# State space gates, heads and second norms: rows as rounded part and rest, spread by one fp32r product each

### Which function is being tuned?

```python
xbc = silu(causal_depthwise_conv(xbc, ssd_conv_w, ssd_conv_b))
dt = softplus(dt_raw + ssd_dt_bias)                # 16 heads
a = -exp(ssd_a_log)
# per chunk: acum = cumsum(dt * a); seg = acum[s] - acum[t]
lmat = exp(where(tril, seg, -inf))
cb = einsum("bsgn,btgn->bgst", cc, bc)
y_diag = einsum("bgst,bgrst,btgrp->bsgrp", cb, lmat, xc)
...
y = (y + ssd_d * xs) * silu(z)
yg = yg * rsqrt(mean(yg * yg, -1) + EPS)           # 4 groups of 256
dq = partial_rope(rms_norm(dq, dil_q_norm_w), positions)   # 12 heads of 64
dk = partial_rope(rms_norm(dk, dil_k_norm_w), positions)   # 12 heads of 64
mqn = rms_norm(mq, mem_q_norm_w)                   # 4 heads of 192
```

### What does the change do?

In the gates stage the 16 rows are made in four copies, on 64 partitions, by weights that are repeated first. A row r then lies on partition r and again on partition r + 32. The first copy is rounded to fp32r, and in the second copy the rounded value is taken off; a fixed fp32r table with ones on partitions r and r + 32 spreads both with one product. In the second norms all three sets of sums go into one bank, over 128 partitions and in copies, and share one scaling, root and reciprocal; the result is split into rounded part and rest in the same way. The tables are wider for it, and the prologue makes the fp32r copy of the selecting table. The diff, cut to its core:

```diff
+SSD_ROW, MEM_ROW = 24, 28
+COPY = 32
...
-    cols["pick"] = np.broadcast_to(t[:, 0:31] == 15, (P, 31))
...
+    u = np.arange(COPY - 1 + P)[None, :]
+    cols["pick"] = np.broadcast_to((u == COPY - 1) | (u == 2 * COPY - 1), (P, u.shape[1]))
+    u = np.arange(COPY - 2 + P)[None, :]
+    cols["pick64"] = (u == COPY - 2 + s // 64) | (u == 2 * COPY - 2 + s // 64)
+    cols["select"] = (s // 64 == t[:, 0:2 * COPY] // COPY) & (s % COPY == t[:, 0:2 * COPY] % COPY)
...
+    cols["part"] = np.where(s % COPY < SSD_ROW, 1 / 64, np.where(s % COPY < MEM_ROW, 1 / (2 * P), 1 / MD))
...
+                dve.tensor_copy(k.select[:], table_of(k, "select")).then_inc(selects, 1)
...
+        weights = k.sb("weights_ssd", [P, KC, ROWS], ctx=ctx)
...
-                    mm = pe.matmul(k.ps[0:n, 0, 0:T], w[:, c, 0:n], k.h[:, c], start=(c == 0), stop=(c == KC - 1))
+                    if c % 4 == 0:
+                        pe.wait_ge(repeated, c // 4 + 1)
+                    mm = pe.matmul(k.ps[0:ROWS, 0, 0:T], weights[:, c], k.h[:, c], start=(c == 0), stop=(c == KC - 1))
...
+                for c in (0, 4):
+                    dve.tensor_copy(weights[:, c:c + 4].rearrange("p c (r h) -> p c r h", h=n),
+                                    w[:, c:c + 4].unsqueeze(2).to_broadcast([P, 4, ROWS // n, n])).then_inc(repeated, 1)
...
-                link(dve.tensor_scalar(z[:], sp_[:], k.nega[0:n, ia:ia + 1], None, ALU.mult))
-                dve.tensor_tensor_scan(g[0:n], one[:], z[:], 0.0, ALU.mult, ALU.add).then_inc(sums, 1)
+                link(dve.tensor_scalar(z[:], sp_[:], k.nega[:, ia:ia + 1], None, ALU.mult))
+                dve.tensor_tensor_scan(g[0:ROWS], one[:], z[:], 0.0, ALU.mult, ALU.add).then_inc(sums, 1)
+                dve.wait_ge(high, 1)
+                low_rows(dve, parts, g).then_inc(low, 1)
...
                 act.activation(sp_[:], sp_[:], ACT.Ln, bias=1.0).then_inc(logged, 1)
+                act.wait_ge(cleared, 1)
+                act.wait_ge(sums, 1)
+                act.activation(parts[:], g[:], ACT.Copy).then_inc(high, 1)
...
 def spread_rows(k, rows):
 
     return lambda b: k.ident[0:rows, b:b + 1].to_broadcast([rows, P])
+
+
+def spread_row(k, b):
+
+    return k.select[:, b:b + 1].to_broadcast([P, P])
+
+
+def low_rows(dve, parts, rows, p0=0):
+
+    lo = slice(p0 + COPY, p0 + 2 * COPY)
+    return dve.tensor_tensor(parts[lo], rows[lo], parts[lo].bitcast(F32), ALU.subtract)
...
                         pe.wait_ge(placed, 3 * (h - 1))
-                    pe.matmul(k.ps[:, h % 2, 0:T], k.ident[:, h:h + 1].to_broadcast([P, P]), g[:], start=True, stop=True).then_inc(spread, 1)
+                    pe.matmul(k.ps[:, h % 2, 0:T], spread_row(k, h), parts[:], start=True, stop=True).then_inc(spread, 1)
...
-                pool.memset(rs[:], 1.0).then_inc(cleared, 1)
-                pool.tensor_copy(pairs_dil[:], col_bc(k.ident[:, DIL:DIL + 24], 64)).then_inc(paired, 1)
-                pool.tensor_copy(pairs_mem[:], col_bc(k.ident[:, MEM:MEM + MH], 64)).then_inc(paired, 1)
+                pool.tensor_copy(pairs_dil[:], col_bc(k.select[:, 0:SSD_ROW].bitcast(F32), 64)).then_inc(paired, 1)
...
                     act.activation(wm[:, e:e + 1], k.col("mem_q", 1, 1), ACT.Copy, scale=half_mask(k, e)).then_inc(halved, 1)
-                act.wait_ge(mean, 3)
-                act.activation(rs[0:MEM + MH], rs[0:MEM + MH], ACT.Sqrt).then_inc(root, 1)
+                act.wait_ge(mean, 1)
+                act.activation(rs[:], rs[:], ACT.Sqrt).then_inc(root, 1)
                 act.wait_ge(angled, 1)
                 act.activation(sn[:], sn[:], ACT.Sin).then_inc(sined, 1)
                 act.activation(cs[:], cs[:], ACT.Sin).then_inc(sined, 1)
+                act.wait_ge(inverse, 1)
+                act.activation(rs_parts[:], rs[:], ACT.Copy).then_inc(high, 1)
                 act.wait_ge(queries_made, 1)
                 for h in range(DILH):
                     act.activation(queries[:, h], k.proj[:, DQ0 + h // 2], ACT.Copy, scale=half_mask(k, h % 2)).then_inc(parted, 1)
                 act.wait_ge(ssd_spread, SSG)
                 act.activation(ssd_gain[:], place_rows(k.ps, P)[:, 4:8], ACT.Copy).then_inc(ssd_done, 1)
 
+            pick_one = pick_rows(k, P)
+
+            def pick_pair(row):
+                return k.pick64[:, COPY - 2 - row:COPY - 2 - row + P]
...
+                pe.matmul(k.ps[:, 7, 0:T], k.ones[0:1, :], posf, start=True, stop=True).then_inc(positions, 1)
                 for b in range(12):
                     pe.wait_ge(dil_squared, b // 2 + 1)
-                    mm = pe.matmul(k.ps[DIL:DIL + 24, 0, 0:T], k.pick64[:, 22 - 2 * b:46 - 2 * b], sq_dil[:, b], start=(b == 0), stop=(b == 11))
-                mm.then_inc(dil_summed, 1)
+                    pe.matmul(k.ps[:, 0, 0:T], pick_pair(2 * b), sq_dil[:, b], start=(b == 0), stop=False)
                 for b in range(8):
                     pe.wait_ge(ssd_squared, b // 2 + 1)
-                    mm = pe.matmul(k.ps[SSD:SSD + SSG, 1, 0:T], k.pick[:, 15 - b // 2:15 - b // 2 + SSG], sq_ssd[:, b], start=(b == 0), stop=(b == 7))
-                mm.then_inc(ssd_summed, 1)
+                    pe.matmul(k.ps[:, 0, 0:T], pick_one(SSD_ROW + b // 2), sq_ssd[:, b], start=False, stop=False)
                 for b in range(6):
                     pe.wait_ge(mem_squared, b // 2 + 1)
                     h, two = heads(b)
-                    select = k.pick64[:, 22 - h:22 - h + MH] if two else k.pick[:, 15 - h:15 - h + MH]
-                    mm = pe.matmul(k.ps[MEM:MEM + MH, 2, 0:T], select, sq_mem[:, b], start=(b == 0), stop=(b == 5))
-                mm.then_inc(mem_summed, 1)
+                    mm = pe.matmul(k.ps[:, 0, 0:T], (pick_pair if two else pick_one)(MEM_ROW + h), sq_mem[:, b], start=False, stop=(b == 5))
+                mm.then_inc(summed, 1)
...
                 pe.wait_ge(paired, 2)
-                pe.wait_ge(inverse, 1)
+                pe.wait_ge(high, 1)
+                pe.wait_ge(low, 1)
                 for i in range(6):
                     for e in range(2):
                         b = 2 * i + e
-                        mm = pe.matmul(k.ps[:, 1 + i, e * T:e * T + T], pairs_dil[:, 2 * b:2 * b + 2].rearrange("p h n -> p (h n)"), rs[:],
+                        mm = pe.matmul(k.ps[:, 1 + i, e * T:e * T + T], pairs_dil[:, 2 * b:2 * b + 2].rearrange("p h n -> p (h n)"), rs_parts[:],
                                        start=True, stop=True)
...
                 for g in range(SSG):
-                    pe.matmul(half(k.ps, 4 + g), k.ident[:, SSD + g:SSD + g + 1].to_broadcast([P, P]), rs[:], start=True, stop=True).then_inc(ssd_spread, 1)
+                    pe.matmul(half(k.ps, 4 + g), spread_row(k, SSD_ROW + g), rs_parts[:], start=True, stop=True).then_inc(ssd_spread, 1)
...
-                dve.wait_ge(cleared, 1)
-                for r0, n, bank, summed, count in ((DIL, 24, 0, dil_summed, 64), (SSD, SSG, 1, ssd_summed, 2 * P), (MEM, MH, 2, mem_summed, MD)):
-                    dve.wait_ge(summed, 1)
-                    dve.tensor_scalar(rs[r0:r0 + n], k.ps[r0:r0 + n, bank, 0:T], 1.0 / count, EPS, ALU.mult, ALU.add).then_inc(mean, 1)
+                dve.wait_ge(summed, 1)
+                dve.tensor_scalar(rs[:], k.ps[:, 0, 0:T], k.part, EPS, ALU.mult, ALU.add).then_inc(mean, 1)
                 link(dve.tensor_scalar(sn[:], ang[:], PI_MAX, -PI_MAX, ALU.min, ALU.max))
                 link(dve.tensor_scalar(cs[:], ang[:], float(np.pi / 2), None, ALU.add))
                 link(dve.tensor_scalar(turn[:], cs[:], float(np.pi), TWO_PI, ALU.is_gt, ALU.mult))
                 link(dve.tensor_tensor(cs[:], cs[:], turn[:], ALU.subtract))
                 dve.tensor_scalar(cs[:], cs[:], PI_MAX, -PI_MAX, ALU.min, ALU.max).then_inc(angled, 1)
                 dve.wait_ge(root, 1)
-                dve.reciprocal(rs[0:MEM + MH], rs[0:MEM + MH]).then_inc(inverse, 1)
+                dve.reciprocal(rs[:], rs[:]).then_inc(inverse, 1)
+                dve.wait_ge(high, 1)
+                low_rows(dve, rs_parts, rs).then_inc(low, 1)
```

More of the change, by code:

```diff
@@ L95, in constants @@
     cols["inv"] = invc
-    cols["pick"] = np.broadcast_to(t[:, 0:31] == 15, (P, 31))
-    cols["pick64"] = (t[:, 0:46] == 22 + s // 64)
-    cols["qk_scale"] = np.where(s < 8, P, 1)
-    cols["qk_eps"] = np.where(s < 8, EPS * P, EPS)
+    u = np.arange(COPY - 1 + P)[None, :]
[3 more added lines that the diff above has]
+    cols["select"] = (s // 64 == t[:, 0:2 * COPY] // COPY) & (s % COPY == t[:, 0:2 * COPY] % COPY)
+    cols["qk_scale"] = np.where(s % COPY < 8, P, 1)
+    cols["part"] = np.where(s % COPY < SSD_ROW, 1 / 64, np.where(s % COPY < MEM_ROW, 1 / (2 * P), 1 / MD))
+    cols["qk_eps"] = np.where(s % COPY < 8, EPS * P, EPS)
     main = np.concatenate([np.asarray(v, np.float32) for v in cols.values()], axis=1)
@@ L557, in _, with table_of @@
                     extra.finish(dve)
+def table_of(k, name):
+    at, width = constants()[1][name]
```

(91 more changed lines are left out.)

### Where does the old version spend its time?

How to read it: one execution, slowest core, us unless ns; L and a number is a source line. 1 busy time by engine, 2 the same in 40 slices (tenths; PEclk the granted TensorE clock), 3 DMA queues, 4 the chain that set the end, 5 groups by cost and what they waited for, 6 DMA issues and landing times. The chain is left out here.

```text
span 3652.1 us, 54737 instructions
## 1 busy us (share of the span) xinstructions
PE 3423.3 (94%) x21795; PEld 3045.8 (83%) x21795; DVE 2542.7 (70%) x3082; ACT 1895.9 (52%) x2068; POOL 108.6 (3%) x63
## 2 busy tenths in 40 slices
PE   5999999999997899999999998997788999999999
PEld 5989889999787688888888887995688999968887
DVE  7867565487665588888888886634754887595665
ACT  3544444263543577667766764533433445564554
POOL 1000000010000010011011100000000000000000
PEclk9999999999997899999999998998999999999999
DMA  7730356368013499999999994541043555405554
GB/s 264 273 115 1 116 220 246 143 205 294 6 70 116 174 365 361 360 360 364 362 360 359 364 339 173 185 162 53 8 155 118 182 184 178 145 1 169 193 195 156
DMA packets 291526, 739.15 MB, mean 202 GB/s; under 512 B 12817, under 2 KB 12818, under 8 KB 285586
## 3 DMA queue, kind: packets, MB, share of 16 engines
q1 hardware_dynamic: 291346, 736.69, 56.9%
HBM read 735.59 MB, written 1.05 MB: 202 GB/s over the span
## 5 line engine op out<-in xcount | busy, mean ns | idle before, releaser
L2143 DVE TENSOR_TENSOR weight_ring_low<-weight_ring,weights_high 128x2048 fp32r<-128x2048 f32 x224 | 508.1, 2310 | 103.2 <-ACT weights_high L2080 103.1
L2080 ACT ACTIVATE weights_high<-weight_ring 128x2048 fp32r<-128x2048 f32 x224 | 415.7, 1908 | 1.9 <-DMA weight_ring<-in_moe_w 1.9
L2008 PE MATMUL psum_all<-weight_ring_low,expert_in_turn_high 128*128 128x512 f32 x896 | 352.6, 394 | 0.0
L3281 PE MATMUL psum_all<-peer_h_high,expert_rows_high 128*128 128x256 f32 x1024 | 291.0, 284 | 5.0 <-DVE expert_rows_low L3329 5.0
L3281 PE MATMUL psum_all<-peer_h_low,expert_rows_high 128*128 128x256 f32 x1024 | 290.7, 284 | 0.0
L3281 PE MATMUL psum_all<-peer_h_high,expert_rows_low 128*128 128x256 f32 x1024 | 290.6, 284 | 0.0
L460 PE MATMUL psum_all<-h_high_projections,high_projections 128*128 128x256 f32 x960 | 273.8, 285 | 11.3 <-DVE h_low_projections L326 8.9
L460 PE MATMUL psum_all<-h_low_projections,high_projections 128*128 128x256 f32 x960 | 271.0, 282 | 0.0
L460 PE MATMUL psum_all<-h_high_projections,weight_ring_low 128*128 128x256 f32 x960 | 270.0, 281 | 0.0
L2143 DVE TENSOR_TENSOR weight_ring_low<-weight_ring,first_weights_high 128x2048 fp32r<-128x2048 f32 x112 | 257.7, 2342 | 2.4 <-issue 2.4
L3303 ACT ACTIVATE expert_rows_high<-expert_rows 128x1024 fp32r<-128x1024 f32 x128 | 135.3, 1058 | 193.0 <-PE psum_all L3281 190.9
(11 more groups left out here) (655 smaller groups left out, 9440.9 us busy)
## 6 DMA issues: line engine op xcount, KB each, us to landing
weight_ring<-in_moe_w SPq DMA_DIRECT2D x336, 1024.0 KB, 5.1
weight_ring<-in_w_in SPq DMA_DIRECT2D x48, 2048.0 KB, 8.6
expert_rows<-in_peer_down SPq DMA_DIRECT2D x128, 512.0 KB, 3.3
expert_rows<-in_peer_up SPq DMA_DIRECT2D x128, 512.0 KB, 3.2
weight_ring<-in_ffn_halves SPq DMA_DIRECT2D x42, 1024.0 KB, 6.0
branch_out<-in_ada_w SPq DMA_DIRECT2D x64, 512.0 KB, 9.9
weight_ring<-in_w_out SPq DMA_DIRECT2D x6, 2048.0 KB, 8.6
weight_ring<-in_ada_w SPq DMA_DIRECT2D x4, 2048.0 KB, 13.8
```

What stands on the lines that cost most here:

```text
L2008: mm = pe.matmul(k.ps[:, q, :], x[:, c], w[:, c], start=(c == 0 and n == 0), stop=(c == KC - 1 and n == 2))
L2080: act.activation(high[q][:, h * HALF:(h + 1) * HALF], k.ring[:, q, h * HALF:(h + 1) * HALF], ACT.Copy).then_inc(high_made[q], 1)
L2143: dve.tensor_tensor(k.low[:, q, part], k.ring[:, q, part], high[q][:, part].bitcast(F32), ALU.subtract).then_inc(low_made[q], 1)
L3281: mm = pe.matmul(half(k.ps, 2 * (s % 3)), w, x[:, c], start=(c == 0 and q == 0), stop=(c == KC - 1 and q == 2))
```

### How fast was the old version?

| what | before |
|---|---|
| time, median of 3 runs | 3657.05 us (3655.64 to 3659.56) |
| span of the profiled execution | 3652.1 us |
| TensorE busy | 3423.3 us, 94% |
| VectorE busy | 2542.7 us, 70% |
| ScalarE busy | 1895.9 us, 52% |
| gates begin / state space products begin | 2487.4 / 2498.4 us |
| heads begin / second norms begin | 2506.1 / 2534.6 us |
| attentions' first scores on VectorE | 2580.4 us |

### What did the forecast say?

VectorE was taken to pace the heads, with no transfer awaited in the edited stages. Heads -1.5, gates +1.0, prologue +0.4 and second norms -4.2 sum to -4.3 us, giving 3652.8 us, range 3648 to 3658.

### Did it help?

About level: a run takes 0.42% more time than it did.

The changed kernel takes 3673.06 us (median of 5 runs, 3670.64 to 3673.82) against 3657.05 us, a ratio of 1.0042 with a 95% interval of 1.0030 to 1.0054. The forecast of 3652.8 us, with 3648 to 3658 as its range, missed, and on the other side. The span of the profiled execution is 3672.0 us where it was 3652.1 us; the two profiled executions lie 4 us further apart than the medians.

What follows compares the result with a forecast made beforehand.

Steps and rivals of the forecast that it cites:

- that what the change does lies in the three stages it edits: Whole kernel: the change acts on about 80 us of a 3652 us span, in three consecutive stages where no transfer is awaited.
- those 80 us: State space heads, state space gates and second norms, three stages in a row; their loss or gain moves the end.
- a lighter TensorE that stays at the low clock: Heads and rotations: clock stays at half, heads lose 2 us, norms gain only 2 us, time 3658.5 us; no chance of its own.
- Heads, forecast 1.5 us off: State space heads: one fp32r product per row replaces two fp32, shortening the first spread and the 1.50 us wait; 1.5 us off.
- TensorE at the full clock keeps up with VectorE: State space heads: VectorE sets the pace, busy 15.82 of 16.00 us, and its steady rhythm loses nothing.
- Gates, forecast 1.0 us on: State space gates: waits for a VectorE weight copy, a ScalarE rounding and a subtraction, 0.4 us per operation; 1.0 us added.
- prologue, 0.4 us on: Prologue: a larger table and one copy add 0.4 us.
- Second norms, forecast 4.2 us off: Second norms: 12 fp32r products replace 24 spreading products; first sine product moves from 2566.38 to about 2562, 4.2 us off.
- The rounding and the subtraction that make the two parts: Second norms, behind the reciprocal: these two operations cost about 1.0 us, included in the 4.2 us off.
- from the spreads to the first sine product: Second norms: VectorE runs six unit steps of 0.75 us back to back; rotations start earlier, partly at the low clock.
- the sums take as many products as before: Second norms: unchanged product count, with one mean, root and reciprocal standing where the last of them stood.

### Why was the prediction wrong?

The forecast was 4.3 us faster, 3652.8 us; measured was 3673.06 us, 16.0 us slower than 3657.05 us.

1. **The step that failed: that what the change does lies in the three stages it edits.** The sum held only terms of those 80 us and of the prologue. The main cause of the outcome lies outside: wider tables pushed every later tile up by 1472 bytes, 64 modulo 128, and this put the streamed halves and the rounded weights of the large fp32r products at the same place modulo 128 bytes as the rests in the weight ring. Each product then starts 120 ns after the last, not 118 ns on average. The first projections, the dense feed-forward part and the second projections have 2880 + 2016 + 1728 = 6624 such products; at 2.2 ns each (the mean of the three paces in the first projections went from 117.8 to 120.0 ns) that is an estimated 14.6 us, and the stretches with these products grew by 15.2 us, of which about 2 us were longer pauses in the feed-forward part. The cause is shown from both sides: the changed kernel with 64 unused bytes behind the tables took 3657.64 us, 0.9999 of the kernel before (0.9990 to 1.0009), and the unchanged kernel with 64 unused bytes there took 3673.44 us, 1.0042 of its time. That it is these operands is shown by moving, in the changed kernel, the streamed halves by 64 bytes and with them only what lies behind them in the same stages: 3656.90 us, 0.9996.

2. **The way named for a slower result, a lighter TensorE that stays at the low clock, did not make the 16 us.** In windows of the slowed stretches the granted clock is 1.00 before and after; these stretches lie ahead of the changed stages; and the changed kernel with 64 bytes of room has the same products in its heads and loses nothing. Within the heads, though, the clock did fall.

3. **Heads, forecast 1.5 us off: this came only where the clock allowed it.** The step said that TensorE at the full clock keeps up with VectorE, whose rhythm the change would leave alone. From the first spread to the end of the stage the time goes with the mean granted clock:

| clock in the heads | old spreads, us | new spreads, us |
|---|---|---|
| 1.00 | 27.32, 27.33 | |
| 0.94 | 28.49 (the kernel before) | 27.39, 26.94 |
| 0.82 | | 29.09 (the changed kernel), 29.07, 29.10 |

At 0.94 the new spreads are 1.10 and 1.55 us quicker than the old, about as forecast. But in three of five traces with them the clock was at 0.82 and the gain was gone, which none of the three traces with the old spreads had. That fits the way of point 2; that the lighter products caused it is not shown by so few traces.

4. **Gates, forecast 1.0 us on, and prologue, 0.4 us on: 0.71 and 0.40 us.** The copy of the weights, the rounding and the subtraction in the gates were forecast to cost 1.0 us: from the last projection to the state space products it took 12.62 us and now takes 13.33 us (12.61 to 12.62 in the three traces with the old gates, 13.31 to 13.33 in the five with the new). The first product of the projections starts at 49.36 us, where it was 48.96 us.

5. **Second norms, forecast 4.2 us off: 2.36 us came** (45.80 us from the stage's first transfer to the first scores of the attentions, now 43.44 us). The rounding and the subtraction that make the two parts cost 0.83 us (from the last scaling to the spreads 4.00, now 4.83 us; forecast 1.0 us), and from the spreads to the first sine product it went from 12.43 to 7.52 us, 4.91 us off (forecast 5.2 us). The step that failed here was "the sums take as many products as before", which put their time at no change: as many, but not in the same time. From the first sum to the last scaling it went from 11.57 to 13.29 us. The three sets had used different columns of the array, and the last products of one ran beside the first of the next; with 128 columns for all they can't. Putting the old narrow sums of the kernel before into the same columns shows it: the overlap at the two joints, 0.86 us each, was gone there too. The Trainium skill describes this in "TensorE: Matmul & The Clock Gate", section "The mechanism": products at different tile positions overlap in the array. The trace agrees, with pairs of starts 0.00 to 0.01 us apart.

The changed stretch as a whole took 150.46 us before and 150.54 us after, and 148.51 to 151.83 us in the other four layouts of the changed kernel, so what the change itself is worth lies within that scatter. The 2.36 us of the norms were used up by the gates (0.71), the heads (0.60), the state space products (0.28) and the attentions behind the norms (0.85), which were not edited: they took 56.68 us at a granted clock of 0.92 after 55.83 us at 0.96.

### What carries over to other kernels?

When a change alters the size of a tile that is allocated early, compare the pace of the dense products in stages that were not edited, first of all: here a shift by 1472 bytes slowed 6624 products by 2.2 ns each, and the estimated 14.6 us are more than the edited stages were forecast to give. Where the program streams fp32r operands, try the places of streamed operand, weights and rests modulo 128 bytes as a parameter of its own: with the rounded weights at 64 and the rest at 0 the changed kernel took 3643.21 us, 14 us less than the kernel before. And products that write few columns may be running beside their neighbours: before widening them, look in the timeline for starts in pairs.

### What did the runs show of the hardware that was not expected?

The pace of the 128x256 fp32r products of the first projections at the full clock, as the mean from one start to the next, ran from 113.0 to 120.1 ns with nothing changed for them but the places of their operands. Slowest were the layouts in which all three operands lay at the same place modulo 128 bytes, be it 0 or 64, with 119.2 to 120.1 ns; the expert grid, which has such a layout, ran at 120.0 ns in every run. Best was the rounded weights off by 64 from the streamed halves and the rests, with 113.0 ns for the products by the rests. Why an offset helps isn't settled: no run took the streamed read and the weight load apart. Nor do the places modulo 128 bytes settle the pace: two layouts that agree in them, with all three operands at 0, differed by 0.8 ns. In the feed-forward part the changed kernel moved by 64 bytes had 119.1, 120.7 and 113.4 ns for its three kinds of product where the kernel before, with the same places, had 118.5, 117.6 and 117.3, the mean being nearly equal.

The Trainium skill, "SBUF — State Buffer", section "Who interferes with whom", lists two read ports for TensorE, one for the streamed operand and one for the weight load, independent of each other. Here moving the rounded weights by 64 bytes, with the streamed halves again at 0 modulo 128, changed the pace from 120.0 to 113.0 ns for the products by the rests, whose own weights had not moved; the load that the trace shows starting beside such a product is the next product's, of rounded weights. The measurement decides, and for this stream the place of one operand is not indifferent to the other. The Trainium skill, "TensorE: Matmul & The Clock Gate", section "Wait — 56ns, not 53.3ns?", puts the time between starts of bf16 products at the columns over 2.4 GHz and about 2.5 ns; by that 256 columns would take an estimated 109.2 ns. No fp32r layout here came down to it: the nearest in the first projections had 113.0 ns.
